# An exact bf16 scatter ahead of the transposes, in the expert loop of a decoder layer

**Trace summary.** One profiled execution on the slowest core, in us unless ns is written; L12 is line 12 of the kernel. 1 busy time (PEld: TensorE's weight loads), 2 busy tenths in 40 slices (PEclk: granted clock), 3 DMA queues, 4 the chain that ended last, 5 costly groups with the idle time before them and its releaser, 6 DMA issues.

```text
span 1318.1 us, 21144 instructions
## 1 busy us (share of the span) xinstructions
PE 1275.5 (97%) x7900; PEld 644.9 (49%) x7901; DVE 454.8 (35%) x1134; ACT 316.0 (24%) x467; POOL 20.3 (2%) x31
## 2 busy tenths in 40 slices
PE   5999999999899999999999999999999999999986
PEld 3689888888543334334334333433433343343322
DVE  1387997334723123213212311321231232132113
ACT  2252002412222222212222221321222222122112
POOL 0010000003000000000000000000000000000000
PEclk9899999999999999999999999999999999999999
DMA  9866579179699999999999999379999999999995
GB/s 304 285 221 200 167 248 303 48 284 319 245 422 421 421 422 422 422 422 422 422 422 422 422 422 422 126 316 422 422 422 379 424 421 422 422 422 422 422 421 235
DMA packets 114447, 468.77 MB, mean 356 GB/s; under 512 B 8897, under 2 KB 61265, under 8 KB 65137
## 3 DMA queue, kind: packets, MB, share of 16 engines
q1 hardware_dynamic: 111024, 460.39, 87.6%
q0 software_dynamic: 1776, 6.73, 1.4%
q10 hardware_dynamic: 1616, 1.23, 0.4%
HBM read 467.26 MB, written 1.05 MB: 355 GB/s over the span
## 4 chain that ended last, share of the span: by engine, by line
PE 80%; SPq 9%; DMA 5%; DVE 4%; issue 1%; ACT 0%; DVEq 0%; ACTq 0%
PE bank L1645 34%; PE bank L1678 17%; PE bank L1243 9%; SPq L328 7%; PE bank L1628 5%; PE bank L1605 4%; PE bank L1659 2%; PE bank L1552 2%; DMA ring<-in_w_gu 2%; PE bank L1522 2%; SPq L339 2%; DMA ring<-in_w_in 2%; DVE rows L811 1%; PE bank L1668 1%; DMA ring<-in_w_ada 1%
## 5 line engine op out<-in xcount | busy, mean ns | idle before, releaser
L1645 PE MATMUL bank<-ring,oT 128*64 128x512 f32 x1584 | 349.7, 595 | 6.4 <-DMA ring<-in_w_gu 5.1
L1188 DVE COPY gates<-bank 128x512 f32<-128x512 f32 x37 | 42.9, 1159 | 592.7 <-PE bank L1645 592.7
L1645 PEld LDWEIGHTS bank<-ring,oT 128*64 128x64 f32 x1584 | 113.2, 137 | 237.0 <-issue 222.1
L1678 PE MATMUL bank<-ring,oT 128*64 128x512 f32 x864 | 191.4, 595 | 0.0
L650 ACT ACTIVATE gates<-bank 128x512 f32<-128x512 f32 x37 | 43.5, 1177 | 456.3 <-PE bank L1645 456.3
L1243 PE MATMUL bank<-hT,ring 128*128 128x256 f32 x640 | 142.4, 380 | 1.1 <-DMA ring<-in_w_in 1.0
L1243 PEld LDWEIGHTS bank<-hT,ring 128*128 128x128 f32 x640 | 120.2, 190 | 20.5 <-issue 4.9
L1678 PEld LDWEIGHTS bank<-ring,oT 128*64 128x64 f32 x864 | 59.6, 137 | 112.4 <-issue 107.6
L1628 PE MATMUL bank<-gates 64*128 64x512 f32 x304 | 75.5, 615 | 0.7 <-ACT gates L659 0.7
L659 ACT ACTIVATE gates<-bank 128x512 f32<-128x512 f32 x37 | 22.1, 597 | 204.9 <-PE bank L1678 204.9
L1605 PEld LDWEIGHTS bank<-cst,qkv 128*128 128x128 bf16 x1824 | 55.3, 98 | 30.4 <-issue 30.4
(11 more groups left out here) (310 smaller groups left out, 1134.8 us busy)
## 6 DMA issues: line engine op xcount, KB each, us to landing
ring<-in_w_gu SPq DMA_DIRECT2D x170, 1024.0 KB, 17.7
ring<-in_w_down SPq DMA_DIRECT2D x88, 1024.0 KB, 20.2
ring<-in_w_ada SPq DMA_DIRECT2D x24, 1024.0 KB, 7.8
ring<-in_w_in SPq DMA_DIRECT2D x22, 1024.0 KB, 9.4
mod<-in_w_gu SPq DMA_DIRECT2D x22, 1024.0 KB, 18.4
rows<-in_w_gu SPq DMA_DIRECT2D x21, 1024.0 KB, 21.4
hT<-in_w_gu SPq DMA_DIRECT2D x21, 1024.0 KB, 20.6
mod<-in_w_down SPq DMA_DIRECT2D x20, 1024.0 KB, 17.4
```

Of the source, the lines that this page charges most:

```text
L1188: v.tensor_copy(chunks(1), B[1][:, :].rearrange("p (v x f) -> p v x f", v=2, f=2)).then_inc(s["gu_v"], 1)
L1645: ins = pe.matmul(B[n][64 * half:64 * half + 64, :], xg[:, u * SLOTS:(u + 1) * SLOTS], w[:, half * F + n * 512:half * F + (n + 1) * 512], ...
L1678: ins = pe.matmul(B[2][64 * half:64 * half + 64, :], actT[:, f * SLOTS:(f + 1) * SLOTS], w[:, (f % 2) * D + half * 512:(f % 2) * D + (half ...
```

**Old kernel.**

- median of 3 runs: 1321.31 us (1319.09 to 1322.07)
- the profiled execution: 1320.46 us, span 1318.1 us, granted clock 0.993
- PE busy: 1275.5 us (97%)
- PE weight loads busy: 644.9 us (49%)
- DVE, ACT busy: 454.8 us (35%), 316.0 us (24%)
- DMA: 468.77 MB, mean 356 GB/s
- in 400 to 500 us of the span: PE busy 100.00, DVE 25.51, ACT 24.16; 421 GB/s

**Task.**

```python
logits = x @ w_router + b_router                       # 256 x 32
top_val, top_idx = lax.top_k(logits, 4); top_w = softmax(top_val)
def expert_block(tok, e):
    gu = x[tok] @ w_gu[e] + b_gu[e]                    # 1024 -> 2048
    gate = minimum(gu[:, :1024], 7.0); up = clip(gu[:, 1024:], -7.0, 7.0)
    act = (up + 1) * gate * sigmoid(1.702 * gate)
    return act @ w_down[e] + b_down[e]                 # 1024 -> 1024
out = segment_sum(y_rows * row_w[:, None], row_tok)    # back to 256 tokens
```

**Change tried.** The result y of a job is scaled by its routing weights on its way out of bank 2 and split into three bf16 parts that add up to it exactly; ScalarE copies it twice, VectorE makes parts two and three. The selection that scatters it holds only 0 and 1, in bf16; it is turned by a product with an identity, whose three extra columns carry the bf16 parts of this expert's routing weights, so that the product also picks the weight of each slot. Turning and scatter now stand ahead of the transposes. The gather stands behind them. The transposes and activations come in three groups (2, 3 and 3 chunks) in banks 2, 0 and 1. One Sigmoid is run ahead of ScalarE's loop.

```diff
@@ ScalarE, the loop of jobs
+            act.activation(mstat[:, 6:7], const("ones")[:, 0:1], ACT.Sigmoid).then_inc(s["ach"], 1)
             with act.Fori(0, J) as j:
                 act.wait_ge(used[GU_UNITS - 1], j + 1)
                 act.activation(chunks(0), B[0]..., ACT.Copy).then_inc(s["gu_a"], 1)
+                act.wait_ge(s["trn"], 3 * j + 1)
+                turned = B[3][:, 0:NT * IW].rearrange("p (t x) -> p t x", t=NT)
+                act.activation(cab.rearrange("p (t x) -> p t x", t=NT), turned[:, :, 0:P], ACT.Copy)
+                act.activation(wsix..., turned[:, :, P:P + 3], ACT.Copy, accum_out=wcol).then_inc(s["c_a"], 1)
+                for q, (c0, c1) in enumerate(THIRDS):
+                    act.wait_ge(s["g_rdy"], 3 * j + q + 1)
+                    act.activation(ts[:, c0 * 64:c1 * 64], tg[:, c0 * 64:c1 * 64], ACT.Sigmoid, scale=ALPHA)...
                 act.wait_ge(s["gat"], j + 2)
                 act.activation(xg, B[3][:, :], ACT.Copy).then_inc(s["xg_a"], 1)
-                for q in range(2):
-                    act.wait_ge(s["g_rdy"], 2 * j + q + 1)
-                    act.activation(ts[:, q * 256:(q + 1) * 256], tg[:, q * 256:(q + 1) * 256], ACT.Sigmoid, scale=ALPHA)...
-                act.wait_ge(s["ctr"], j + 2)
-                act.activation(cab, B[3][:, 0:NT * P], ACT.Copy).then_inc(s["c_a"], 1)
                 act.wait_ge(used[UPE - 1], j + 1)
-                act.activation(ysb, B[2][:, :], ACT.Copy).then_inc(s["y_a"], 1)
+                act.wait_ge(s["c_a"], j + 2)
+                act.activation(ypart[0], B[2][:, :], ACT.Copy, scale=wcol).then_inc(s["y_a"], 1)
+                act.activation(ysb, B[2][:, :], ACT.Copy, scale=wcol).then_inc(s["y_a"], 1)
@@ VectorE, the loop of jobs, behind the activations
+                dve.wait_ge(s["y_a"], 2 * j + 4)
+                chain_j(v.tensor_tensor(ysb, ysb, ypart[0], ALU.subtract))
+                settle_j()
+                chain_j(v.tensor_copy(ypart[1], ysb))
+                settle_j()
+                v.tensor_tensor(ypart[2], ysb, ypart[1], ALU.subtract).then_inc(s["y_rdy"], 1)
@@ TensorE
-            def scatter(i, last=False):
-                h = slice(64 * (i % 2), 64 * (i % 2) + 64)
-                return pe.matmul(B[OUT_BANK + i][:, :], cab[h, (i // 2) * P:(i // 2 + 1) * P], ysb[h, :], ...)
+            def scatter(last=False):
+                for t in range(NT):
+                    for part in range(3):
+                        for half in range(2):
+                            h = slice(64 * half, 64 * half + 64)
+                            ins = pe.matmul(B[OUT_BANK + 2 * t + half][:, :], cab[h, t * P:(t + 1) * P], ypart[part][h, :], ...)
@@ TensorE, a job, behind the gate and up product
-                pe.wait_ge(s["selg"], j + 3)
+                pe.wait_ge(s["selw"], j + 1)
+                for t in range(NT):
+                    pe.matmul(B[3][:, t * IW:t * IW + P + 3], swt[:, t * P:(t + 1) * P], identw3[:, t, 0:P + 3], start=True, stop=True)
+                pe.wait_ge(s["y_rdy"], j + 1)
                 pe.wait_ge(s["c_a"], j + 1)
-                gather()
-                for q in range(2):
+                scatter().then_inc(s["ctr"], 1)
+                for q, (c0, c1) in enumerate(THIRDS):
...
-                for i in range(2 * NT):
-                    scatter(i)
-                pe.wait_ge(s["selw"], j + 1)
-                pe.wait_ge(s["xg_a"], j + 2)
-                for t in range(NT):
-                    ins = pe.transpose(B[3][:, t * P:(t + 1) * P], swt[:, t * P:(t + 1) * P], ident)
-                ins.then_inc(s["ctr"], 1)
+                pe.wait_ge(s["selg"], j + 3)
+                pe.wait_ge(s["c_a"], j + 2)
+                gather().then_inc(s["gat"], 1)
```

More of the change, by code:

```diff
@@ L192, in build @@
         ysb = ffn[:, 1024:1536]
-        cab = ffn[:, 1536:1536 + NT * P]
+        cab = ffn[:, 1536:1536 + NT * P // 2].bitcast(BF16)
+        ypart = [mbx[:, 2 * D + 512:2 * D + 768].bitcast(BF16), mbx[:, 2 * D + 768:3 * D].bitcast(BF16), ffn[:, 1664:1920].bitcast(BF16)]
         def chunks(n):
@@ L201, in build @@
         tg, tu, ts = zT[:, 256:768], oT[:, 1024:1536], oT[:, 1536:2048]
-        swt = zT[:, 0:NT * P]
+        swt = zT[:, 0:NT * P // 2].bitcast(BF16)
+        wpart = zT[:, 128:128 + 3 * NT * NE // 2].bitcast(BF16)
+        IW = P + 4
+        THIRDS, THIRD_BANK = ((0, 2), (2, 5), (5, 8)), (2, 0, 1)
+        wcol, wsix = ssum[:, 0:1], mx[:, 0:6]
         at = CONST["cos"][0]
@@ L205, in build @@
         rt = zT[:, 384:1024]
-        wtT = ffn[:, 1792:1920]
+        wtT = ffn[:, 1920:2048]
         bdn = mbx[:, 2 * D:2 * D + 512]
@@ L212, in build @@
         sgat = lv[:, 256:256 + NT * SLOTS // 2].bitcast(BF16)
+        identw = lv[:, 384:384 + IW].bitcast(BF16)
+        identw3 = identw.rearrange("p (t x) -> p t x", t=NT)
         GF, GM, SH2, G2 = (mod[:, i * D:(i + 1) * D] for i in range(4))
@@ L221, in build @@
             pt_a ob_ps ob_a mod_a mod_v ya_ps ya_v mix_ps mix_v mix_q xss hss hb0 eps_in pch x1 h2 hb1 h2t_ps h2t lg_ps lg_v ex_a
-            sel_v pos_ps cnt_v wts_v wt_ps wt_v tab_v selg gat xg_a gu_a gu_v
+            sel_v pos_ps y_rdy wts_v wt_ps wt_v tab_v selg gat xg_a gu_a gu_v
             trn g_rdy sg_rdy act_v ctr c_a y_a sc fss fsr fo out_d vch ach scratch_dead bgu_in
@@ L410, in _ @@
                                    bias_in[b, :, :, f, :]).then_inc(s["bgu_in"], 16)
+            pool.memset(mbx[:, 2 * D + 512:3 * D], 0.0).then_inc(s["pch"], 1)
             first = slice(0, D)
@@ L414, in _ @@
             pool.tensor_tensor(gv[1][:, first], gv[0][:, first], hb[:, 0, 0, :], ALU.subtract).then_inc(s["pch"], 1)
-            pool.wait_ge(s["pch"], 1)
+            pool.wait_ge(s["pch"], 2)
             pool.tensor_copy(hb[:, 1, 0, :], gv[1][:, first]).then_inc(s["pch"], 1)
-            pool.wait_ge(s["pch"], 2)
+            pool.wait_ge(s["pch"], 3)
             pool.tensor_tensor(hb[:, 2, 0, :], gv[1][:, first], hb[:, 1, 0, :], ALU.subtract).then_inc(s["hb1"], 1)
@@ L421, in _ @@
             pool.wait_ge(s["hb1"], NT)
-            pool.memset(ffn[:, 1024:1536 + NT * P], 0.0).then_inc(s["cnt_v"], 1)
+            pool.memset(ffn[:, 1536:1920], 0.0).then_inc(s["y_rdy"], 1)
         @block.scalar
@@ L645, in _ @@
             act.sem_inc(s["c_a"], 1)
-            act.sem_inc(s["y_a"], 1)
-            act.sem_inc(s["sg_rdy"], 2)
+            act.sem_inc(s["y_a"], 2)
+            act.sem_inc(s["sg_rdy"], 3)
+            act.activation(mstat[:, 6:7], const("ones")[:, 0:1], ACT.Sigmoid).then_inc(s["ach"], 1)
             with act.Fori(0, J) as j:
@@ L650, in _ @@
                 act.activation(chunks(0), B[0][:, :].rearrange("p (v x f) -> p v x f", v=2, f=2), ACT.Copy).then_inc(s["gu_a"], 1)
+                act.wait_ge(s["trn"], 3 * j + 1)
+                turned = B[3][:, 0:NT * IW].rearrange("p (t x) -> p t x", t=NT)
+                act.activation(cab.rearrange("p (t x) -> p t x", t=NT), turned[:, :, 0:P], ACT.Copy)
+                act.activation(wsix.rearrange("p (t i) -> p t i", t=NT), turned[:, :, P:P + 3], ACT.Copy, accum_out=wcol).then_inc(s["c_a"], 1)
+                for q, (c0, c1) in enumerate(THIRDS):
+                    act.wait_ge(s["g_rdy"], 3 * j + q + 1)
+                    act.activation(ts[:, c0 * 64:c1 * 64], tg[:, c0 * 64:c1 * 64], ACT.Sigmoid, scale=ALPHA).then_inc(s["sg_rdy"], 1)
                 act.wait_ge(s["gat"], j + 2)
                 act.activation(xg, B[3][:, :], ACT.Copy).then_inc(s["xg_a"], 1)
-                for q in range(2):
-                    act.wait_ge(s["g_rdy"], 2 * j + q + 1)
-                    act.activation(ts[:, q * 256:(q + 1) * 256], tg[:, q * 256:(q + 1) * 256], ACT.Sigmoid, scale=ALPHA).then_inc(s["sg_rdy"], 1)
-                act.wait_ge(s["ctr"], j + 2)
-                act.activation(cab, B[3][:, 0:NT * P], ACT.Copy).then_inc(s["c_a"], 1)
                 act.wait_ge(used[UPE - 1], j + 1)
-                act.activation(ysb, B[2][:, :], ACT.Copy).then_inc(s["y_a"], 1)
+                act.wait_ge(s["c_a"], j + 2)
+                act.activation(ypart[0], B[2][:, :], ACT.Copy, scale=wcol).then_inc(s["y_a"], 1)
+                act.activation(ysb, B[2][:, :], ACT.Copy, scale=wcol).then_inc(s["y_a"], 1)
             act.activation(mstat[:, 0:1], const("ones")[:, 0:1], ACT.Sqrt).then_inc(s["ach"], 1)
@@ L1126, in _ @@
             dve.sem_inc(s["gu_v"], 1)
-            dve.sem_inc(s["act_v"], 2)
+            dve.sem_inc(s["act_v"], 3)
             past = oT[:, 512:512 + MAXJ * NE].rearrange("p (j e) -> p j e", j=MAXJ)
@@ L1150, in _ @@
             v.tensor_copy(posj3[:, :, 0:1], posm3[:, :, 0:1]).then_inc(s["tab_v"], 1)
+            wp3 = [wpart[:, i * NT * NE:(i + 1) * NT * NE] for i in range(3)]
+            for t in range(NT):
+                chain(v.tensor_copy(identw3[:, t, 0:P], ident))
+            chain(v.tensor_copy(wp3[0], wts))
+            settle()
```

(87 more changed lines are left out.)

**Forecast.** TensorE was taken as the limit until the last full-ring stall, then weight transfers: 1321.3 - 17 (26 jobs at 0.65 us) + 1 (last job) = 1305 us, with 1296 to 1314 to hold it 8 times in 10.

**Outcome.** The edit saved 0.51% of the run time.

The changed kernel takes 1314.83 us (median of 7 runs, 1311.62 to 1317.67) against 1321.31: the ratio is 0.9949, 95% interval 0.9935 to 0.9963, which is 4.9 to 8.6 us less. The forecast was 1305 us; the direction held, the size did not.

A forecast was written before the change was run, and what follows sets the result against it.

The forecast's parts named there:

- The scatter's price: TensorE's scatter in each job: twelve bf16 products in six overlapping pairs take 1.4 us, where it took 1.92 us.
- The rival: TensorE's scatter: paired row halves do not overlap in bf16, scatter takes 2.8 us, total about 1338 us; slower given 0.07.
- The saving of a job: TensorE's period per job: 0.5 from the scatter + 0.25 from the turning - 0.1 for waiting = 0.65 us less.
- Turning the selection: TensorE's selection transpose in each job: from 0.36 us to about 0.1, counted as 0.25 us saved.
- The new order: Gather and transposes change places on TensorE; the gather waits for ScalarE's two copies out of its bank, perhaps 0.1 us.
- the savings of all 26 jobs before the last stall: Jobs before the ring's last full stall, near 1015 us: 26 x 0.65 makes that stall end 17 us earlier.
- The last job: End of the kernel: a second copy and three VectorE steps before a shorter scatter lose 1 us.
- later jobs do not count: Jobs behind the last stall: their savings turn into TensorE's waits for weights and do not move the end.
- ScalarE's two table loads a job: ScalarE's loop: the two loads probably go from it; they bound nothing, so no time was credited.

**Why the prediction missed: a job saved less than forecast, and a wait in the middle was left out.**

**The main cause of the measured gain is the cheaper scatter in bf16.** (The scatter is the product that adds a job's result to its tokens; a job is up to 64 rows of one expert, and jobs are counted from zero.) With the bf16 scatter and turning but the old order of TensorE's steps the kernel took 1311.9 us against 1321.06 of the kernel before in the same series, 9.2 us less. With the new order but the float32 scatter and turning it took 1323.8 us, 2.7 us more. Together that makes 6.4 us less; the changed kernel measured 6.5 us less. Both of these kernels keep the three groups and the Sigmoid ahead of the loop, so their effect stands in both numbers; as the two add up to the whole, little is left for it. In a job the scatter gives 0.52 us and the turning 0.14. The placement ahead of the transposes is a loss that the scatter pays for.

**The scatter's price was right.** The prediction took six overlapping pairs of bf16 products at 0.235 us, 1.4 us in place of 1.92; measured 1.40. The rival, that the two 64-row halves would not overlap, did not happen: twelve products of 512 columns took half of 12 x 0.235. The Trainium skill ("TensorE: Matmul & The Clock Gate", Part 3: Packing small matmuls — row/col tiling) says that matmuls at different tile positions of the array run concurrently; this trace agrees, for halves of 64 rows that write different banks.

**The saving of a job was taken at 0.65 us and is 0.43 us.** This is the largest miss: over 26 jobs it takes 5.9 us from the forecast. Two terms failed. Turning the selection was to save 0.25 us and saved 0.14 (0.36 to 0.22). The new order was to cost 0.1 us, as a wait for ScalarE's copies; transposes and gather together grew from 2.41 to 2.65 us. Of those 0.24 us some 0.15 are that wait: with one ScalarE step to empty the bank the transposes' stretch is 1.01 us, with three it is 1.16. The gather's own stretch is 0.08 us longer in both kernels with the new order (1.49 against 1.41); why was not found. Put in the old order, the same bf16 steps have a period of 24.85 us, 0.60 under the kernel before: the 0.65 that was forecast was nearly right for that kernel.

**That the savings of all 26 jobs before the last stall count was wrong in the middle.** A stall is a time in which the ring of weights is full and no transfer is issued. The prediction looked at where the ring is full and did not ask where it runs empty. An expert that takes two jobs uses its weights twice, and the transfers get ahead. Between two such experts TensorE uses up this lead, as an expert's weights take 29.8 us to come and a job takes 25. Before the change the lead lasted; a faster job empties it at job 13, which waited 1.5 us in the changed kernel and 4.2 us with the old order. What jobs 0 to 12 save beyond that lead is lost; only what the 13 jobs from there to the last stall save still moves the end. That also caps the idea: by an estimate from the old order's 4.2 us at 0.60 us a job, even the forecast 0.65 us a job, 16.9 us over 26 jobs, would have lost more than 4 us there.

**The sum by the traces.** 26 x 0.425 = 11.05 us saved, less 1.5 us of waiting in job 13, is 9.6 us between the first job's gate and up product and the transfer that ends the last stall (649.94 to 640.36). The last job gives back 1.8 us (22.76 to 24.52), where 1 was forecast: its scatter waits 3.28 us for a second copy and three VectorE steps, before 0.70 us for one copy. With 0.1 us between the two that leaves 7.7 us; the median moved 6.5, and its interval of 4.9 to 8.6 holds both. In the two profiles job 0 also ends 1.8 us later, a term that the prediction did not have, and the spans differ by 5.9 us (1318.1 to 1312.2). Of the 9.8 us between forecast and measured time the shorter saving of a job makes 5.9, the wait in job 13 1.5 and the last job 0.8; some 1.6 us are not accounted for.

**That later jobs do not count was right.** From the restart of the transfers behind the last stall to the end of the last job's gate and up product, six kernels took 279.2 to 279.6 us. Four more products in each of the last 12 jobs gave 1315.4 us, the changed kernel's 1314.8 within noise; in the first 25 jobs they cost 8.7 us, 1323.5 us.

**ScalarE's two table loads a job were rightly given no price.** They are gone from the loop (37 of 1283 ns each at two lines before), and ScalarE's busy time fell from 316.0 to 259.9 us. From 400 us on TensorE had waited for ScalarE once before the change, 0.7 us at the last scatter. And with the loads gone, but the float32 scatter in the new order, a job took 25.56 us, longer than the 25.45 before. The Trainium skill ("ScalarE: Activation LUTs", What ACT_TABLE_LOAD costs) states about 1283 ns for the load itself, as the rows do.

**What stays open.** In the profiles job 0 ends 1.8 to 3.9 us later in the four kernels with the bf16 scatter than before, and 0.3 us later in the one with the float32 scatter. The difference is there by 48 us of the span, in a stage whose code the change leaves alone. There the granted clock fell for a time in each profile: from 30 to 45 us it was 0.68 before and 0.51 in the changed kernel, and the first float32 projection started at 44.85 and 48.16 us. The clock alone does not order them: with the float32 scatter it was 0.56, and the projection started at 45.30. With one profile a kernel it can't be said whether this is chance. Chance is large enough: where job 0 ended latest, with the extra products in the last 12 jobs, the profiled execution took 1318.62 us, and the five of that kernel 1311.04 to 1318.62. The three groups in place of two, and the Sigmoid ahead of the loop, were not run alone; no step that they touch shrank.

**What to carry to other kernels.**

Where a slower stream and a busy engine take turns as the limit, mark both on a time line: where the queue stands full and where the engine's lead runs out. In this kernel, work saved counted only from the last point at which the lead ran out to the last full queue, plus what the lead still held. A step moved so that it hides one wait can open another on the buffer it shares: count how many steps must end before the bank is free, and look at the last turn of the loop, where no following work hides a longer chain.

**What the runs showed of the hardware.**

Twelve bf16 products in six pairs take 1.40 us where four float32 products in two pairs take 1.92: a three-part exact split costs 73% of float32. Making one part twice adds 0.43 us for four products, 0.217 us a pair. One product alone would take about 0.235 us, an estimate from the gather's 0.029 us for 64 columns, so a pair costs no more than one of its products. Turning a 0/1 selection by a bf16 product of 131 columns takes 0.11 us where the float32 transpose takes 0.18. In the kernel with four more products in each of the last 12 jobs, TensorE had 3.3 us without work ahead of the last scatter, and the granted clock was 0.62 on average from 1306 to 1310 us:

```profile
1306.00:1310.00 4.00, 2.42 (x12) 0.68 (x12) 2.05 (x4) 2.36 (x8) 0.00 (x0) 0.62 0.00 0
```

That is a window (length, then PE, PEld, DVE, ACT and POOL busy, granted clock, DMA share, GB/s). The timeline of PE there:

```profile
1306.58 0.72 PE L1659 MATMUL bank<-mbx,gates 64*128 64x512 bf16 x4 [3.28 <-DVE gates L1236]
...
1307.51 1.06 PE L1659 MATMUL bank<-mbx,gates 64*128 64x512 bf16 x4
```

In the loop such a group of four has a duration of 0.60 us. The clock does not always fall in time to matter: the changed kernel has the same pause of 3.28 us, and its last scatter ran its groups of four in 0.61 and 0.59 us. So a pause just before the end costs its own length, and in some executions a part of the clock behind it: of the four profiles with this pause, two (those with doubled products) have a last scatter of 2.4 to 2.5 us and two of 1.5 to 1.6.
